# Projections in the order q, k, u, v in one step of a hybrid decoder

**Trace summary.** How to read it: one execution, slowest core, us unless ns; L and a number is a source line. 1 busy time by engine, 2 the same in 40 slices (tenths; PEclk the granted TensorE clock), 3 DMA queues, 4 the chain that set the end, 5 groups by cost and what they waited for, 6 DMA issues and landing times.

```text
span 716.0 us, 13798 instructions
## 1 busy us (share of the span) xinstructions
PE 597.4 (83%) x6181; PEld 367.5 (51%) x6181; DVE 222.2 (31%) x549; ACT 88.5 (12%) x232; POOL 51.3 (7%) x57
## 2 busy tenths in 40 slices
PE   8999999999999999999677678675877767786683
PEld 7778777775573555555343344343443334443341
DVE  4259996972140362322111111111111111111113
ACT  2312232311101330000000000000000000000003
POOL 4136430112000000000000000000000000000000
PEclk9999999999999999999898878898788988899887
DMA  9985989987999399999999999999999999999981
GB/s 303 303 334 208 326 181 426 376 350 315 411 424 415 126 376 407 422 423 427 424 424 424 423 427 428 421 424 424 427 424 422 426 426 425 424 422 427 420 350 73
DMA packets 41379, 269.15 MB, mean 376 GB/s; under 512 B 9845, under 2 KB 10673, under 8 KB 22880
## 3 DMA queue, kind: packets, MB, share of 16 engines
q1 hardware_dynamic: 28960, 229.34, 79.2%
q0 software_dynamic: 3072, 35.19, 12.0%
q10 hardware_dynamic: 9287, 3.73, 2.1%
HBM read 266.01 MB, written 2.46 MB: 375 GB/s over the span
## 4 chain that ended last, share of the span: by engine, by line
DMA 49%; PE 38%; DVE 6%; issue 3%; ACT 2%; ACTq 1%; POOL 0%; SPq 0%; DVEq 0%; POOLq 0%
DMA ring<-w_up 43%; PE bank L1371 11%; PE bank L1613 4%; PE bank L1630 4%; PE bank L1476 3%; DMA ring<-w_in 3%; PE bank L1544 2%; DVE ring L1025 2%; PE bank L1387 2%; DMA ring<-cache_k,ridx 2%; PE bank L1355 2%; PE bank L1567 2%; PE bank L1402 1%; PE bank L1462 1%; DMA x<-x_prompt 1%
## 5 line engine op out<-in xcount | busy, mean ns | idle before, releaser
L1371 PE MATMUL bank<-ring,front 128*32 128x256 f32 x1856 | 160.9, 482 | 89.2 <-DMA ring<-w_up 78.1
L1371 PEld LDWEIGHTS bank<-ring,front 128*32 128x32 f32 x1856 | 86.1, 138 | 147.2 <-issue 123.4
L1233 DVE COPY front<-bank 128x256 f32<-128x256 f32 x32 | 13.6, 425 | 235.1 <-PE bank L1371 235.1
L1567 PE MATMUL bank<-hT,ring 128*128 128x264 f32 x256 | 59.8, 389 | 1.5 <-DMA ring<-w_in 1.1
L1387 PE MATMUL bank<-ring,front 128*32 128x256 f32 x928 | 55.4, 379 | 0.0
L848 ACT ACTIVATE front<-bank 128x128 f32<-128x128 f32 x32 | 8.9, 278 | 372.9 <-PE bank L1379 372.9
L1567 PEld LDWEIGHTS bank<-hT,ring 128*128 128x128 f32 x256 | 47.7, 190 | 11.2 <-issue 2.1
L1355 PE MATMUL bank<-front 128*32 128x256 f32 (+1 forms) x768 | 52.3, 385 | 0.3 <-DVE front L1136 0.3
L1476 PE MATMUL bank<-hT,ring 128*128 128x264 f32 x192 | 44.6, 389 | 0.0
L1243 DVE COPY front<-bank 128x256 f32<-128x256 f32 x32 | 13.6, 425 | 86.7 <-PE bank L1387 86.7
L1387 PEld LDWEIGHTS bank<-ring,front 128*32 128x32 f32 x928 | 30.0, 110 | 20.1 <-issue 0.5
(11 more groups left out here) (322 smaller groups left out, 565.7 us busy)
## 6 DMA issues: line engine op xcount, KB each, us to landing
ring<-w_gate SPq DMA_DIRECT2D x28, 2048.0 KB, 41.9
ring<-w_up SPq DMA_DIRECT2D x28, 2048.0 KB, 38.7
ring<-w_down SPq DMA_DIRECT2D x28, 2048.0 KB, 41.3
ring<-w_in SPq DMA_DIRECT2D x8, 2048.0 KB, 21.5
x<-w_gate SPq DMA_DIRECT2D x3, 2048.0 KB, 42.4
x<-w_up SPq DMA_DIRECT2D x3, 2048.0 KB, 38.0
x<-w_down SPq DMA_DIRECT2D x3, 2048.0 KB, 41.9
ring<-w_out SPq DMA_DIRECT2D x2, 2048.0 KB, 16.5
```

Source lines behind the costliest of these rows:

```text
L1371: last = m.matmul(bank[GATEUP][32 * g:32 * g + 32, 0:256], xgT[:, k % 2, k // 2], w[:, k, 256 * (g % 2):256 * (g % 2) + 256], start=k == 0 ...
L1567: last = m.matmul(out[:, 0:TOK], w[:, k, cols], hT[:, k, 0:TOK], start=k == 0, stop=k == DK - 1)
```

**Starting point.**

- time, three runs: 720.68 us (717.95 to 722.97)
- span of the profiled execution: 716.0 us
- TensorE busy: 597.4 us (83%)
- VectorE busy: 222.2 us (31%)
- GpSimd busy: 51.3 us (7%)
- DMA bytes, mean rate: 269.15 MB, 376 GB/s
- DMA share of 280 to 716 us, rate: 0.97, 407 GB/s
- TensorE busy in 280 to 716 us: 326.6 us of 436

**Reference program.**

```python
z = rmsnorm(x) @ w_in
u, q, k, v, f_logit, g_logit = jnp.split(z, [o1, o2, o3, o4, o5], axis=-1)
pool_out, pool_new = pool_mixer(u, state_pool, past, w_pool, pool_scale)
att = fox_sample(q, k, v, logf, cache_k, cache_v, cache_logf, page_table)   # fox_prompt for the prompt
x = x + merge_branches(pool_out, att, gates, w_up_pool, w_up_att, w_out)
x = x + hier_moe(rmsnorm(x), w_router_group, ..., w_gate, w_up, w_down)
y = rmsnorm(x, norm_final)
```

**Modification.** The four groups of projections run in the order q, k, u, v; the steps that turn u and k to token rows change places, and the window sums, the pool step and the new-key products move with them. The code of each step is unchanged. The assignment of buffers follows from the list.

```diff
-        PLAN = Q[:2] + [("forget", 0)] + Q[2:3] + [("fsum", 0)] + Q[3:] + [("pages", 0)] + U[:1] + [("nat", C_Q)] + U[1:2] + [("forgetT", 0)] + U[2:3] + [("bias", 0)] + keys(0)[:1] + U[3:] + keys(0)[1:2]
-        PLAN += K[:1] + keys(0)[2:3] + [("nat", C_U), ("psum", 0), ("psum", 1)] + K[1:2] + keys(0)[3:] + [("pool", 0), ("psum", 2)] + K[2:3] + keys(1)[:2] + K[3:] + keys(1)[2:] + [("psum", 3)]
-        PLAN += V[:1] + [("nat", C_K), ("sprod", 0)] + keys(2)[:2] + V[1:2] + keys(2)[2:] + [("snew", 0)] + V[2:3] + [("scores", 0)] + keys(3)[:1] + V[3:] + [("smax", 0)]
+        PLAN = Q[:2] + [("forget", 0)] + Q[2:3] + [("fsum", 0)] + Q[3:] + [("pages", 0)] + K[:1] + [("nat", C_Q)] + K[1:2] + [("forgetT", 0)] + K[2:3] + [("bias", 0)] + keys(0)[:1] + K[3:] + keys(0)[1:2]
+        PLAN += U[:1] + keys(0)[2:3] + [("nat", C_K), ("sprod", 0)] + U[1:2] + keys(0)[3:] + [("snew", 0)] + U[2:3] + keys(1)[:2] + U[3:] + keys(1)[2:]
+        PLAN += V[:1] + [("nat", C_U), ("psum", 0), ("psum", 1)] + keys(2)[:2] + V[1:2] + keys(2)[2:] + [("pool", 0), ("psum", 2)] + V[2:3] + [("scores", 0)] + keys(3)[:1] + [("psum", 3)] + V[3:] + [("smax", 0)]
```

**After the run.** Run time went up by 0.66%.

The changed kernel takes 725.56 us (median of nine runs, 720.96 to 726.24) beside 718.57 us (717.95 to 722.97) for the kernel before. The ratio is 1.0066, 95% interval 1.0042 to 1.0091: slower, by about 4.7 us of 718.6. Every time in this part is the profiled execution's own, and that one took 726.04 us with a span of 723.9 us, against 716.0 us before. The first is an execution from the upper end and the second one from the lower end (31 other executions of the kernel before have spans of 716.0 to 720.6 us), so their ledger adds up to 7.9 us, not to 4.7.

The account below looks back on a forecast made before the run. TensorE was taken to set the pace from 54 to 154 us, its waits of 3.1 us bounding the gain. Terms 1.09 + 0.86 + 0.71 = 2.7 us, taken as 2.3 us, gave 718.4 us, range 715 to 722.

Parts of the forecast that it names:

- five short waits: TensorE, 54 to 154 us: its only idle time, 1.09, 0.22 twice, 0.71 and 0.86 us, 3.1 us in all, bounding the gain.
- 1.09 us wait: TensorE's wait for the first gate weights: they take a buffer freed about 3 us earlier, so the 1.09 us goes.
- The 0.86 us wait for the page maximum: TensorE's wait for VectorE's page maximum: the earlier gather of batch 5 brings it some 5 us sooner, so 0.86 us goes.
- The 0.71 us before a later product of probabilities and values: TensorE's wait before a product of probabilities and values: 0.71 us, probably going with the page maximum's wait.
- reach the end in full: After the gain: an earlier start frees expert-weight buffers earlier, the DMA stream moves along, so all of it reaches the end.
- The forecast gain of 2.3 us: Whole kernel: 2.3 us taken from a sum of 2.7 us, since part may return as other short waits.
- the sum's three terms: TensorE waits removed: 1.09 us for gate weights, 0.86 us for the page maximum, 0.71 us before probabilities and values; 2.7 us.
- The pool sums move some 15 us later: Pool sums come some 15 us later, but their first reader stands at 113 us, so no wait was expected.
- 5.19 us wait: VectorE's wait for pages at 116 us: the gather of batch 5, moved before GpSimd's last pool-sum step, removes 5.19 us.
- The slower way that the prediction named: Around 62 us batch 3's pages and gate weights share DMA engines; gate weights land 2 to 3 us later; about 723.5 us.

**Why the prediction was wrong.**

The prediction said 718.4 us, 2.3 us faster than the 720.68 us of that time; the kernel became slower by 0.66%.

**The main cause is a PSUM bank that is emptied too late, and the clock behind it.** The change puts the pool step behind four key products on VectorE, right ahead of the first attention scores on TensorE. Both use one PSUM bank, and the program lets TensorE write the scores to it only when VectorE has read the pool step's result out. VectorE finished its products and emptied the bank at 83.6 us; TensorE had been idle for 3.39 us. Then its granted clock fell to 0.54 for 10 us, which cost 4.4 us more. With the pool step's result in another bank, the scores started without a wait although VectorE was as late; with dummy matmuls in the wait, the clock stayed at 1.00, the first gate came 4.4 us earlier and the kernel was 0.23% slower than the kernel before, not 0.66%.

**A second cause stands behind the first.** Once the pool step was moved forward, or put in another bank, the kernel still took 723.5 and 724.3 us, 0.6% more than before. The change also has GpSimd gather batch 5's pages 19 us earlier, and that gather is then in flight when ScalarE issues the router's loads. Its four issues took 6.8 to 9.5 us in place of 4.65 us, its copy of the probabilities came late, TensorE waited 2.6 to 9.6 us and lost its clock again. The early gather alone, put in the kernel before, made it 1.67% slower, with issues of 15.74 us; the changed order with the bank wait removed and the gather late again took 718.0 us, 0.3% less than the kernel before. So the place of the gather is shown as the cause; how it lengthens the issues is not. In the profiled execution of the change itself this cause is not at work: the bank wait had pushed the router loads to 99.98 us, when the gather had landed (98.6 us), and they took 3.2 us. One loss hid the other.

**Step by step.** That TensorE sets the pace there, and that its five short waits of 3.1 us bound the gain, was right. That the first gate weights would come about 3 us earlier, and their 1.09 us wait go, was right: their load was issued at 61.8 us, not 65.1, and landed at 82.0 us, not 84.9; with the pool step early TensorE came to the first gate at 85.65 us and did not wait. The 0.86 us wait for the page maximum went too, but not only by the early gather as forecast: it was also gone with the gather late again. The 0.71 us before a later product of probabilities and values was said to go probably; it stayed in every kernel run. That a change there would reach the end in full was right, with 7.7 us at the first expert and 7.9 us at the end. The forecast gain of 2.3 us is close to the 2.2 us measured without the new waits (0.3% of 720.4 us), but the interval is 0.7 to 3.5 us, and one of the sum's three terms did not come.

**The step that failed** is the sum's assumption that moving steps takes away waits and adds next to none on TensorE; it set aside 0.4 us (2.3 for 2.7) for new ones. "The pool sums move some 15 us later, but their first reader stands at 113 us, so I expect no wait there" looked at the reader of the pool's data only, and not at the next user of its bank, the scores at 78 us; nor was the new-key product checked, which now stands behind a third key product and cost 1.09 us at 59 us in that execution. The price of a wait was also counted as its length; with the clock it was 7.8 us for 3.39. And the early gather was booked as a pure gain for VectorE, whose 5.19 us wait cost TensorE at most 0.86 us, while with it ScalarE's four issues took up to 15.74 us in place of 4.65. The slower way that the prediction named, gate weights landing late, did not happen: they were early, as said.

What stays open: what ScalarE waits for inside a long issue is not shown, and the late gather was not tried with the bank wait left in place. And only one execution of the changed kernel has a trace. Its nine runs fall into 720.96 to 723.07 us (four) and 725.56 to 726.24 us (five), about 4 us apart, and in the upper ones the mean granted clock is 0.907 to 0.911, in the lower ones 0.913 to 0.917. That fits a clock that falls behind the bank wait in some executions only, and it would explain why the ratio shows 4.7 us and the traced execution 7.9 us. It is argued from those numbers, not shown.

**What to carry to other kernels.**

When steps are reordered in a kernel whose engines each walk the list in order, check for every moved step who uses its PSUM bank or buffer next, not only who reads its result, and on which other work the emptying engine is busy just then. Price a wait on a TensorE that is otherwise hardly idle with the clock behind it: here 2.6 to 3.4 us of wait cost another 1.6 to 4.4 us. And before a transfer is started earlier for an engine that has slack, look at which in-order engine issues DMAs in that stretch and has urgent work behind them.

**What the runs showed of the hardware.**

Issuing a DMA can hold the issuing engine for long. The four router loads are 32 KB each, in runs of 32 bytes, and ScalarE's issues of them took these times:

| kernel | gather of batch 5 issued | router issues start | four issues take |
|---|---|---|---|
| changed, gather behind the router loads | 101.60 us | 92.47 us | 3.2 us |
| changed | 84.09 us | 99.98 us | 3.23 us |
| changed, dummy matmuls in the wait | 84.08 us | 95.58 us | 4.66 us |
| before | 103.29 us | 91.17 us | 4.65 us |
| changed, other bank | 85.33 us | 95.33 us | 6.82 us |
| changed, pool step early | 84.46 us | 91.78 us | 7.41 us |
| changed, pool step and new-key products early | 84.47 us | 90.99 us | 9.46 us |
| before, early gather | 84.76 us | 92.88 us | 15.74 us |

In the five kernels of the changed order with the gather at 84 to 85 us, the hold shrinks the later the router loads come. The last row does not fit that line: its router loads come later than in two of them, and its hold is the longest. There the second load of gate weights was in flight until 102.6 us as well, not until 93.4 us, and the kernel before is at 4.65 us without the gather, with that load in flight until 95.3 us; so the other transfers in flight seem to count too. What ScalarE waits for inside an issue is shown by no row. The Trainium skill, "DMA: Bandwidth & Descriptors", section "Issuing engines are not separate DMA queues", says that DMAs from all engines share the same DMA engines, which the traces bear out in so far as a gather issued by GpSimd made ScalarE's issues longer. It also says that the time the sequencer takes to start one is "usually small relative to the DMA itself"; here it was 15.74 us for 128 KB, and the measurement decides.

The clock's price did not grow with the wait: 3.39 us of wait cost 4.4 us afterwards, 3.00 us cost 1.6 us, and 10.39 us cost 2.6 us (16.08 us from the first product to the gate after the first pool matrix, against 13.51 us).
